# Intra-chunk decay matrices of an SSD scan: four per PSUM bank, with dt folded into x

**Profiler page.** How to read it: one execution, slowest core, us unless ns; L and a number is a source line. 1 busy time by engine, 2 the same in 40 slices (tenths; PEclk the granted TensorE clock), 3 DMA queues, 4 the chain that set the end, 5 groups by cost and what they waited for, 6 DMA issues and landing times.

```text
span 12170.3 us, 131540 instructions; the slowest of 8 cores (12076.3 to 12170.3 us)
## 1 busy us (share of the span) xinstructions
PE 5955.3 (49%) x32440; PEld 3235.4 (27%) x32440; DVE 4072.7 (33%) x7050; ACT 2656.7 (22%) x4757; POOL 1597.5 (13%) x1153
## 2 busy tenths in 40 slices
PE   7956865555555554122433433443340066666666
PEld 3422432323333332000332323333230022222222
DVE  2222123222222222233555555655552022222222
ACT  2122222222232222000322322222230011111111
POOL 0000121000220000000112121211212011111111
PEclk8977965555655555555666766666675577777777
DMA  4433300000000000100221212222123533332333
GB/s 129 112 103 114 97 26 5 8 7 7 30 13 7 8 8 25 51 20 18 88 66 53 87 59 71 67 78 74 46 94 94 148 99 107 100 113 91 100 102 109
DMA packets 620042, 801.59 MB, mean 66 GB/s; under 512 B 47548, under 2 KB 469116, under 8 KB 602396
## 3 DMA queue, kind: packets, MB, share of 16 engines
q1 hardware_dynamic: 619308, 793.18, 21.2%
HBM read 650.65 MB, written 142.41 MB: 65 GB/s over the span
## 4 chain that ended last, share of the span: by engine, by line
PE 44%; DVE 19%; DMA 11%; ACT 9%; issue 8%; POOL 6%; SPq 2%; DVEq 1%; ACTq 0%; POOLq 0%
PE psb L316 7%; PE psb L596 6%; DVE sb_Pt L918 3%; PE psb L1139 3%; PE psb L1121 3%; PE psb L1125 3%; PE psb L805 2%; PE psb L1106 2%; PE psb L598 2%; PE psb L458 2%; PE psb L837 2%; ACT sb_wnd L902 2%; ACT sb_Et L601 2%; DMA sb_ftl<-ft_s 2%; PE psb L248 2%
## 5 line engine op out<-in xcount | busy, mean ns | idle before, releaser
L316 PE MATMUL psb<-sb_u,sb_wb 128*128 128x512 bf16 (+1 forms) x4464 | 875.1, 357 | 9.1 <-DVE sb_u L298 7.0
L596 PE MATMUL psb<-sb_qT,sb_selm 16*128 16x128 f32 x2048 | 810.0, 496 | 0.5
L604 DVE SCALAR_TENSOR_TENSOR sb_MT<-sb_Et,sb_dt_t,sb_scT 128x128 bf16<-128x128 f32 x1024 | 359.7, 351 | 1321.8 <-PE psb L596 801.1
L1106 PE MATMUL psb<-sb_p2mix,sb_p2wo 128*128 128x512 bf16 x1024 | 240.5, 400 | 821.1 <-DMA sb_p2wo<-wo_s 821.1
L601 ACT ACTIVATE sb_Et<-psb,sb_q_t 128x128 f32<-128x128 f32 x1024 | 375.6, 367 | 1220.8 <-PE psb L598 1167.6
L805 PE MATMUL psb<-sb_hcin,sb_dg 128*128 128x512 bf16 x960 | 298.4, 483 | 662.2 <-POOL sb_dg L799 356.6
L596 PEld LDWEIGHTS psb<-sb_qT,sb_selm 16*128 16x128 f32 x2048 | 509.3, 307 | 133.6 <-issue 34.7
L316 PEld LDWEIGHTS psb<-sb_u,sb_wb 128*128 128x128 bf16 x4464 | 402.4, 98 | 481.8 <-issue 16.8
L920 POOL TENSOR_TENSOR sb_Pt<-sb_bufC,sb_bufA 128x2048 f32<-128x2048 bf16 x64 | 258.9, 4045 | 1737.0 <-DVE sb_bufA L794 1737.0
L628 POOL TENSOR_TENSOR sb_ysb<-sb_ysb,sb_yt 128x512 f32<-128x512 f32 x128 | 161.5, 1262 | 2315.2 <-DVE sb_yt L624 2315.2
L918 DVE TENSOR_TENSOR sb_Pt<-sb_bufC,sb_bufA 128x2048 f32<-128x2048 bf16 x64 | 382.7, 5980 | 165.1 <-POOL sb_Yb L926 104.8
(11 more groups left out here) (235 smaller groups left out, 11455.4 us busy)
## 6 DMA issues: line engine op xcount, KB each, us to landing
sb_ftl<-ft_s SPq DMA_DIRECT2D x128, 1024.0 KB, 7.7
sb_p2wg<-wg_s SPq DMA_DIRECT2D x176, 256.0 KB, 3.3
sb_p2wu<-wu_s SPq DMA_DIRECT2D x176, 256.0 KB, 4.8
sb_p2wd<-wd_s SPq DMA_DIRECT2D x64, 704.0 KB, 4.2
pj_fm<-sb_stg SPq DMA_DIRECT2D x36, 1025.0 KB, 7.5
sb_h3l<-h_s SPq DMA_DIRECT2D x256, 128.0 KB, 2.4
sb_p2wo<-wo_s SPq DMA_DIRECT2D x64, 512.0 KB, 4.0
sb_hcin<-pj_fm SPq DMA_DIRECT2D x24, 1025.0 KB, 6.8
```

The lines of the kernel that those rows point to most:

```text
L316: S.op("pe", lambda e, kc=kc: e.matmul(psb[b][:, 0:w], lhsT=wb[wi][:, kc, 0:128], rhs=u[:, kc, o:o + w], start=(kc == 0), stop=(kc == KC - ...
L596: S.op("pe", lambda e: e.matmul(psb[rb][:, ro:ro + 128], lhsT=selm[:, col, :], rhs=qT[:, c, :], start=True, stop=False), reads=["selm", (" ...
L604: S.op("dve", lambda e: e.scalar_tensor_tensor(out=MT[mi][:, :], in0=Et[ei][:, :], scalar=dt_t[:, c, col:col + 1], in1=scT[:, :], op0=ALU. ...
L1106: S.op("pe", lambda e, kc=kc: e.matmul(psb[b][:, 0:W2], lhsT=wo[wi][:, kc, :], rhs=mixt[:, kc, :], start=(kc == 0), stop=(kc == 15)), read ...
```

**Timings so far.**

| what | value |
|---|---|
| device time of the profiled execution | 12171.81 us |
| its span (slowest core, core 1) | 12170.3 us |
| TensorE busy | 5955.3 us (49%) |
| VectorE busy | 4072.7 us (33%) |
| ScalarE busy | 2656.7 us (22%) |
| GpSimd busy | 1597.5 us (13%) |
| mean granted clock, cores 0 to 3 / 4 to 7 | 0.655 / 0.658 to 0.659 |
| transpose of `q_t` (L572), 64 of them, one | 372 ns |
| copy to `qT` (L574), 64 of them, one | 267 ns |

**Reference program.**

```python
def ssd_chunked(x, dt, a_h, bm, cm):      # T = 128 tokens per chunk
    xr = (x * dt[..., None]).reshape(b, c, T, G, R, P)
    a = (dt * a_h).reshape(b, c, T, G, R)
    a_cs = jnp.cumsum(a, axis=2)
    a_t = jnp.moveaxis(a_cs, 2, -1)
    seg = a_t[..., :, None] - a_t[..., None, :]
    causal = jnp.tril(jnp.ones((T, T), dtype=bool))
    decay_ts = jnp.exp(jnp.where(causal, seg, -jnp.inf))
    scores = jnp.einsum('bctgn,bcsgn->bcgts', cr, br)
    y_diag = jnp.einsum('bcgrts,bcsgrp->bctgrp', scores[:, :, :, None] * decay_ts, xr)
    ...   # chunk states, carried state, y_off
    return (y_diag + y_off).reshape(b, L, H, P)
```

**Patch.** The matrices are made four at a time (two heads, two directions) in one 512-column PSUM bank. The bias of Exp becomes a product with a selector of 512 columns (`selbc`), the mask is one product of 512 columns (`nm4`), the four selector products with the row stay, and Exp and the multiply by the scores run once on 512 columns. The factor dt moves into x: GpSimd writes `xdt` twice a chunk, once for each direction. The transposes of `q_t`, which ran for all chunks ahead of the backward loop, move into the chunk, behind the copy of the scores.

```diff
+            for quad in range(4):
+                for i_ in range(4):
+                    col_ = (i_ % 2) * 8 + 2 * quad + i_ // 2
+                    S.op("dve", ... tensor_scalar(out=selbc[:, quad, i_, :], in0=selm[:, col_, :], scalar1=-1.0, ..., op0=ALU.mult), ...)
+            for i_ in range(4):
+                S.op("dve", ... tensor_copy(out=nm4[:, i_, :], in_=nmask[:, i_ % 2, :]), ...)
...
-                for c in range(J):
-                    b = 4 + c % 2
-                    S.op("pe", lambda e, c=c: e.transpose(out=psb[b][0:16, 0:128], in_=q_t[:, c, :], identity=ident_f[:, :]), ...)
-                    S.op("act", lambda e, c=c: e.activation(out=qT[:, c, :], in_=psb[b][0:16, 0:128], func=AF.Copy), ...)
...
-                    for hl in range(8):
-                        for d_ in range(2):
-                            col = d_ * 8 + hl
-                            S.op("pe", ... matmul(psb[rb][:, ro:ro + 128], lhsT=selm[:, col, :], rhs=qT[:, c, :], start=True, stop=False), ...)
-                            S.op("pe", ... matmul(psb[rb][:, ro:ro + 128], lhsT=ident_b[:, :], rhs=nmask[:, d_, :], start=False, stop=True), ...)
-                            S.op("act", ... activation(out=Et[ei][:, :], in_=psb[rb][:, ro:ro + 128], func=AF.Exp, bias=q_t[:, c, col:col + 1]), ...)
-                            S.op("dve", ... scalar_tensor_tensor(out=MT[mi][:, :], in0=Et[ei][:, :], scalar=dt_t[:, c, col:col + 1],
-                                                                 in1=scT[:, :], op0=ALU.mult, op1=ALU.mult), ...)
-                        (three products of this head into psb[3]: MT[m0] and MT[m1] with x, ddiag with x)
+                    S.op("pe", ... transpose(out=psb[0][0:16, 128:256], in_=q_t[:, c, :], identity=ident_f[:, :]),
+                         reads=["q_t", "ident_f", kx("scT")], writes=[("ps", 0)])
+                    S.op("act", ... activation(out=qTc[qi][:, :], in_=psb[0][0:16, 128:256], func=AF.Copy), ...)
+                    for d_ in range(2):
+                        S.op("pool", ... tensor_tensor(out=xdt[xi_], in0=x_tok[:, c, :], in1=dt_t[:, c, d_ * 8:d_ * 8 + 8] broadcast, op=ALU.mult), ...)
+                    for quad in range(4):
+                        rb = 1 + quad % 2
+                        ei = quad % 2
+                        S.op("pe", ... matmul(psb[rb][:, :], lhsT=qTc[qi][:, :], rhs=selbc[:, quad, :, :], start=True, stop=False), ...)
+                        S.op("pe", ... matmul(psb[rb][:, :], lhsT=ident_b[:, :], rhs=nm4[:, :, :], start=False, stop=False), ...)
+                        for i_ in range(4):
+                            col = (i_ % 2) * 8 + 2 * quad + i_ // 2
+                            S.op("pe", ... matmul(psb[rb][:, i_ * 128:(i_ + 1) * 128], lhsT=selm[:, col, :], rhs=qTc[qi][:, :], start=False, stop=(i_ == 3)), ...)
+                        S.op("act", ... activation(out=Et[ei] (128x512), in_=psb[rb][:, :], func=AF.Exp), ...)
+                        S.op("dve", ... tensor_tensor(out=MT[ei][:, :, :], in0=Et[ei][:, :, :], in1=scT broadcast over 4, op=ALU.mult), ...)
+                        (the same three products for each of the quad's two heads, with xdt in place of x for MT)
```

More of the change, by code:

```diff
@@ L398, in build @@
             q_t = T(ph, "q_t", [128, J, 16], F32)
-            qT = T(ph, "qT", [16, J, 128], F32)
+            qTc = [T(ph, "qTc%d" % i, [16, 128], F32) for i in range(2)]
+            selbc = T(ph, "selbc", [16, 4, 4, 128], F32)
+            nm4 = T(ph, "nm4", [128, 4, 128], BF16)
+            xdt = [T(ph, "xdt%d" % i, [128, 512], BF16) for i in range(4)]
             stb_all = T(ph, "stb_all", [128, J, 512], BF16)
@@ L406, in build @@
             scT_l = [T(ph, "scT%d" % i, [128, 128], F32) for i in range(2)]
-            Et = [T(ph, "Et%d" % i, [128, 128], F32) for i in range(2)]
-            MT = [T(ph, "MT%d" % i, [128, 128], BF16) for i in range(4)]
+            Et = [T(ph, "Et%d" % i, [128, 4, 128], F32) for i in range(2)]
+            MT = [T(ph, "MT%d" % i, [128, 4, 128], BF16) for i in range(2)]
             zt_ = [T(ph, "zt%d" % i, [128, 512], BF16) for i in range(2)]
@@ L426, in build @@
                  reads=["selm"], writes=["selm"])
+            for quad in range(4):
+                for i_ in range(4):
+                    col_ = (i_ % 2) * 8 + 2 * quad + i_ // 2
+                    S.op("dve", lambda e, quad=quad, i_=i_, col_=col_: e.tensor_scalar(out=selbc[:, quad, i_, :], in0=selm[:, col_, :], scalar1=-1.0, scalar2=None, op0=ALU.mult),
+                         reads=["selm"], writes=[("selbc", quad, i_)])
+            S.merge("selbc", [("selbc", q_, i_) for q_ in range(4) for i_ in range(4)])
+            for i_ in range(4):
+                S.op("dve", lambda e, i_=i_: e.tensor_copy(out=nm4[:, i_, :], in_=nmask[:, i_ % 2, :]), reads=["nmask"], writes=[("nm4", i_)])
+            S.merge("nm4", [("nm4", i_) for i_ in range(4)])
             S.dma(cw[:, :, :], I["ssd_cw"].rearrange("p (g j) -> p g j", j=5), writes=["cw"])
@@ new lines, in build @@
+                    qi = c % 2
+                    S.op("pe", lambda e: e.transpose(out=psb[0][0:16, 128:256], in_=q_t[:, c, :], identity=ident_f[:, :]),
+                         reads=["q_t", "ident_f", kx("scT")], writes=[("ps", 0)])
+                    S.op("act", lambda e: e.activation(out=qTc[qi][:, :], in_=psb[0][0:16, 128:256], func=AF.Copy),
+                         reads=[("ps", 0)], writes=[("qTc", qi)])
+                    for d_ in range(2):
+                        xi_ = qi * 2 + d_
+                        S.op("pool", lambda e, d_=d_, xi_=xi_: e.tensor_tensor(out=xdt[xi_][:, :].rearrange("p (h d) -> p h d", d=64),
+                                                                               in0=x_tok[:, c, :].rearrange("p (h d) -> p h d", d=64),
+                                                                               in1=dt_t[:, c, d_ * 8:d_ * 8 + 8].unsqueeze(2).broadcast_to([128, 8, 64]), op=ALU.mult),
+                             reads=["x_tok_all", "dt_t"], writes=[("xdt", xi_)])
@@ new lines, in build @@
+                    for quad in range(4):
+                        rb = 1 + quad % 2
+                        ei = quad % 2
+                        S.op("pe", lambda e, quad=quad: e.matmul(psb[rb][:, :], lhsT=qTc[qi][:, :], rhs=selbc[:, quad, :, :].rearrange("k i t -> k (i t)"), start=True, stop=False),
+                             reads=[("qTc", qi), "selbc"], writes=[("ps", rb)])
+                        S.op("pe", lambda e: e.matmul(psb[rb][:, :], lhsT=ident_b[:, :], rhs=nm4[:, :, :].rearrange("p i t -> p (i t)"), start=False, stop=False),
+                             reads=["ident_b", "nm4"], writes=[("ps", rb)])
+                        for i_ in range(4):
+                            col = (i_ % 2) * 8 + 2 * quad + i_ // 2
+                            S.op("pe", lambda e, i_=i_, col=col: e.matmul(psb[rb][:, i_ * 128:(i_ + 1) * 128], lhsT=selm[:, col, :], rhs=qTc[qi][:, :], start=False, stop=(i_ == 3)),
+                                 reads=["selm", ("qTc", qi)], writes=[("ps", rb)])
+                        S.op("act", lambda e: e.activation(out=Et[ei][:, :, :].rearrange("p i t -> p (i t)"), in_=psb[rb][:, :], func=AF.Exp),
+                             reads=[("ps", rb)], writes=[("Et", ei)])
+                        S.op("dve", lambda e: e.tensor_tensor(out=MT[ei][:, :, :], in0=Et[ei][:, :, :], in1=scT[:, :].unsqueeze(1).broadcast_to([128, 4, 128]), op=ALU.mult),
+                             reads=[("Et", ei), kx("scT")], writes=[("MT", ei)])
+                        for hh_ in range(2):
+                            hl = 2 * quad + hh_
+                            h = g2 * 8 + hl
+                            osl = slice(hl * 64, (hl + 1) * 64)
+                            S.op("pe", lambda e, hh_=hh_, osl=osl: e.matmul(psb[3][:, osl], lhsT=MT[ei][:, hh_ * 2, :], rhs=xdt[qi * 2][:, osl], start=True, stop=False),
+                                 reads=[("MT", ei), ("xdt", qi * 2)], writes=[("ps", 3)])
+                            S.op("pe", lambda e, hh_=hh_, osl=osl: e.matmul(psb[3][:, osl], lhsT=MT[ei][:, hh_ * 2 + 1, :], rhs=xdt[qi * 2 + 1][:, osl], start=False, stop=False),
+                                 reads=[("MT", ei), ("xdt", qi * 2 + 1)], writes=[("ps", 3)])
+                            S.op("pe", lambda e, h=h, osl=osl: e.matmul(psb[3][:, osl], lhsT=ddiag[:, h, :], rhs=x_tok[:, c, osl], start=False, stop=True),
+                                 reads=[("ddiag", h), "x_tok_all"], writes=[("ps", 3)])
```

**Estimate beforehand.** It took each head's or quad's serial path, led by in-order TensorE, as the bound. A partly raised clock gave 39.4 us a chunk; 64 x -0.35 - 30 led to 12150 us, range 11930 to 12600.

**Outcome.** New time over old: 1.0122, so slower.

| | before | after |
|---|---|---|
| device time, median | 12217.08 us (12118.22 to 12378.19) | 12328.25 us (12302.97 to 12439.99) |
| span of the slowest core in the profile | 12170.3 us | 12301.4 us |
| median span, cores 0 to 3 / 4 to 7 | 12124.7 / 12088.9 us | 12275.1 / 12268.6 us |

The ratio is 1.0122, with a 95% interval from 1.0083 to 1.0162: the change makes the kernel slower by about 1.2%. Executions fall into a fast and a slow state, and the ratio is worked out from fast ones alone, so it is not the quotient of the two medians.

A forecast was written before the change was run, and what follows sets the result against it.

The forecast's parts named there:

- one serial path: In the two 32-chunk loops, a head runs serially through selector products and masks, Exp, multiply, products with x; recurs every 3.46 us.
- The 2.7 us forecast for the transpose at the chunk's start: Inside each chunk, the transpose waits for the scores' copy and adds an estimated 2.7 us.
- The return ahead of the loops: Transposes removed from ahead of the loops were to return some 30 us in all.
- The low-clock price of a quad: In the chunk loops at 1.2 GHz, a quad was to take about 7.8 us, against 6.9 us for two heads.
- The four selector products: In each quad, four selector products on TensorE were to take 4 x 0.72 us at the low clock.
- The wide product: In front of each quad, one 512-column fp32 product in two passes was to take some 2.0 us.
- the mask: In each quad, the wide mask on TensorE was to take 0.4 us.
- The step that failed: In the chunk loops, 5.3 us of TensorE work may raise the clock; one or two of four quads cold, 39.4 us a chunk.
- The other way that the prediction named: In the chunk loops, fp32 selector products never raise the clock, giving 12560 us; chance of slower 0.37.

**Why the prediction was wrong.**

The main cause of the outcome is the place of the transposes of `q_t`. The change moved them from ahead of the backward loop into every chunk, behind the copy of the scores on ScalarE, which itself waits for the state update. The first selector product then starts 2.91 us behind the scores' product in place of 0.24 us, 64 times, while the four quads (the groups of four matrices) take 27.6 us against 27.4 us for the eight heads before. Two runs show that it is this: with each transpose issued one chunk ahead the changed kernel took 0.997 of the time before (interval 0.9926 to 1.0013), and the kernel before with this move alone took 1.0138 (1.0103 to 1.0174), as much as the whole change (1.0122).

The prediction had this cost in its sum. What it had wrong is what should have paid for it. Point by point:

- That a head, and a quad after it, is one serial path through TensorE, ScalarE and VectorE was right. The chain of the changed kernel has each of them in turn, and with the wide selector product (512 columns, in place of Exp's bias) in bf16, 1.5 us shorter, a quad shrank from 6.9 to 5.45 us on average (a chunk of 34.2 us less the 12.4 us that are not quads, over four).
- The 2.7 us forecast for the transpose at the chunk's start was right (2.67 us). The return ahead of the loops was forecast at 30 us and is about 20 us, from what came back ahead of the second loop.
- The low-clock price of a quad, 7.8 us, was too high; it is 6.9 us. The four selector products were taken at 0.72 us each, as they stand in the chain before with a mask product behind each. Run one after another, the four take 2.0 us in all, not 2.9 us. The wide product was right at 2.0 us, the mask at 0.54 us for 0.4 us.
- The step that failed is the clock. The prediction took the 5.3 us of nearly unbroken TensorE work in a quad as enough to raise it, since the convolutions had 0.85, and gave two and a half of four quads the high level, at 5.2 us in place of 7.8, which brought the sum to 39.4 us a chunk, below the 39.75 us before. In the loops of the changed kernel the clock stayed 0.50, and a chunk took 42.77 us. With the measured 2.93 us more a chunk and about 20 us returned, the sum without a rise is 64 x 2.93 - 20 = +168 us; the ratio on 12217 us is +149 us, with an interval of 101 to 198 us.

The other way that the prediction named, fp32 selector products that never raise the clock, is what happened, but at 12328 us and not at its 12560 us, because the quads were cheaper than priced. That 12328 us lies inside the stated range is in part luck: the rise that did not come and the quads priced 0.9 us too high pull the sum in opposite directions.

Why the clock stayed low: the convolutions work on all 128 rows, the selector products on 16. Zero rows up to 128, with the same products and columns, raised the clock in the first loop to 0.71 and cut a chunk from 42.8 to 35.3 us. Filling TensorE's wait in each quad with 128-row products, the 16-row products left as they were, left it at 0.51. So in this loop the 16 rows of the selector products kept the clock low, and the wait for Exp and the multiply alone was not the cause; rows and wait changed together were not run.

Products over 128 rows did not have the high level everywhere either. The kernel before has a stretch right behind the convolutions in which TensorE is busy 29.41 of 35 us on fp32 products over 128 rows with 16 or 128 columns, and the granted clock is 0.50 there too (columns: window, length, busy time of TensorE, of its weight loads, of VectorE, ScalarE and GpSimd, granted clock, DMA share, GB/s):

```profile
1740.00:1775.00 35.00, 29.41 (x134) 26.82 (x134) 2.97 (x7) 5.26 (x16) 2.04 (x2) 0.50 0.00 0
```

The Trainium skill, TensorE: Matmul & The Clock Gate, section What's actually happening, says that the gate follows how busy the engine has lately been; the trace agrees only in part: in the filled quads TensorE works almost throughout, and the clock stays at 0.51.

The same page of the Trainium skill, section Why this matters for your kernels, says that one product over 32 rows takes the time of one over 128; the trace agrees at the low clock for 16 rows, 2.04 us for a chunk's first wide product over 16 rows and 2.04 us over 128.

The gain that batching could have given was spent inside the quad. One Exp and one multiply per four matrices save hand-overs, but the bias that Exp had for nothing became an fp32 product of 2.0 us, 256 times 2.0 = 512 us on TensorE's part of the path. With it in bf16, and the transposes ahead, a chunk took 34.2 us and the kernel 0.9713 of the time before (interval 0.948 to 0.9946).

GpSimd's two multiplies for dt are ruled out: they are in the run with the transposes ahead, which lost nothing.

**What to carry to other kernels.**

Before a bias or a mask is moved from one engine into a product to batch an instruction, price the product on the engine whose order sets the path, from rows with the same type, columns and neighbours at the clock that the stretch has. Whatever is prepared per step and depends on nothing in the step is issued a step ahead, in a place where its engine waits; put at the step's start behind another engine's copy, a transpose of 0.39 us and a copy of 0.28 us cost 2.7 us in each step. A rise of the clock belongs in a forecast only if a stretch with the same kind of products, in type, rows and columns, has it in the trace.

**What the runs showed of the hardware that was not expected.**

- The granted clock did not follow how long TensorE was occupied: 0.51 with quads filled almost without a gap by fp32 products over 16 rows and bf16 products over 128, 0.71 in the first loop with the gaps left and the fp32 products over 128 rows, and 0.50 in a stretch of the kernel before with TensorE busy 29.4 of 35 us on fp32 products over 128 rows with 16 or 128 columns.
- fp32 selector products of 128 columns cost 0.72 us each when a bf16 product follows each one, and 0.5 us each in a row of four, at the same clock (0.50); no run here tests why.
- In the changed kernel VectorE starts 0.1 us after Exp ends in the first two quads of a chunk, and 0.45 us after it in the last two (Exp at 2615.29 us, multiply at 2615.99 us; in the third and fourth quads the multiply starts 1.04 us after Exp). From the third quad on the multiply also writes a buffer that an earlier quad of the same chunk used, but no run here tests that this is the reason.
